# A norm's shift product behind the reciprocal, modulation chunks one place later, and a mixer chunk that runs on the raw residual

## The chip, the cores and the metric

The kernel runs on one core of a Trainium2 chip. The metric is the device time of one execution in microseconds, and lower is better. The kernel before was timed three times: 2920.65, 2921.87 and 2923.53 us, so its median is 2921.87 us.

## The reference

A sequence of 512 tokens of width 1024 goes through a first block of two hybrid layers and a second block of one mixer and one layer of experts, all in fp32.

```python
def hybrid_layer(x, c, ...):                       # twice
    sh_m, sc_m, g_m, sh_f, sc_f, g_f = split(c @ w_ada + b_ada, 6)
    h = rms_norm(x) * (1 + sc_m) + sh_m
    x_lru, q_down, kv_down, k_rope, gate_a, gate_b = split(h @ w_in)
    y_a = rg_lru(conv(x_lru), ...)                 # gates of 8 blocks, a scan over the tokens
    y_b = mla(q_down, kv_down, k_rope, ...)        # attention
    y = sigmoid(gate_a) * y_a + sigmoid(gate_b) * y_b
    x = x + g_m * (y @ w_out)
    h = rms_norm(x) * (1 + sc_f) + sh_f
    gate, up = split(h @ w_ffn_in, 2)
    return x + g_f * ((silu(gate) * up) @ w_ffn_out)

x = rms_norm(x, final_norm_g)                      # after the two layers
h = rmsnorm(x, norm1_g)                            # the mixer's norm, straight behind it
p = h @ w_in_2                                     # q, k, v, o, 8 gate columns, u
x = x + mixer(p) @ w_out_2                         # mLSTM and multi-scale pooling
x = x + moe_ffn(rmsnorm(x, norm2_g), ...)          # 32 experts, top 4
```

## The kernel before, in words

The residual X lies transposed in SBUF as 8 blocks of 128 columns by 512 tokens. Every large product is a row of *chunks*: SyncE loads 1 MB of weights into one of four RAW slots, ScalarE copies them rounded to WHI (`high`, L158), VectorE subtracts to get the rest, WLO (`low`, L168), and TensorE does each product three times (`split3`, L214 to 218: high by high, low by high, high by low). The activations are split in the same way into HH and HL. A chunk of 48 matmuls of 128x512 covers two blocks of 128 output columns. Each engine's program is one fixed list written by hand. On VectorE, `feed(n + 2)` ahead of a chunk's own work makes the WLO of the chunk two places on; what stands ahead of it in the list must end first.

A hybrid layer runs the chunks lru 0 to 3, q, kv, ga 0 to 3, gb 0 to 3, ukv, uq, out 0 to 3, then fi 0 to 10, fo 0 to 7, fi 11 to 21, fo 8 to 15 (fi and fo are the two products of the ffn). In layer 0 the chunks of the modulation (`c @ w_ada`) for both layers lie between them: VectorE multiplies such a chunk by c (L614 to 617, `ada`), and the lists `OWN_AFTER` (L91) and `NEXT_AFTER` (L92) name the chunk behind which each is loaded and worked. `feed` works it in its turn between the WLOs.

At a norm TensorE doesn't wait for the normalised rows. The first chunk behind it (lru 0 for the norm t = 0 of layer 1, fi 0 for t = 1; `unscaled`, L1079) works on the residual times the scale alone, split as each block of the residual comes (`raw_high` on ScalarE L378, `raw_low` on VectorE L651). The column sums of the squares are done by TensorE within it (`stat`, L1014, at block 2), ScalarE takes the root, VectorE the reciprocal (L685), TensorE spreads it over the partitions (`root`, L1031, at block 3), and VectorE then runs a loop over 8 blocks (`norm`, L679: L696 nt, L699 HL) for the chunks that follow. The finished raw product is multiplied by the spread reciprocal and gets the shift: `shifted` (L176 to 188), 8 operations of 128x256 on VectorE, multiplies the shift by the chunk's weights. Before, it stands ahead of the residual of out 3 (t = 1), or in layer 0's last ffn-out chunks (t = 0). The residual of an out chunk is added for both its blocks, then both squares are summed (L922), then both raw lows made.

The lru's gates of pair i (`gates`, L1102: 8 matmuls into four banks) follow lru chunk i+1, and a chain over ScalarE and VectorE (tanh L440, exp, scan) works on each pair.

At the end of layer 1 there is no such raw chunk. TensorE sums the squares of X and of X times the final gain (`stat(2)`, L1289; banks 4 and 5), two reciprocals are made (one of them from the other), both are spread (`root(0)`, `root(1)`, L2033), and VectorE's loop (L1826 to 1837) makes nh = X times gg times the spread reciprocal, and HL, while ScalarE makes HH (L1702). TensorE starts the mixer's first chunk pair (the gate columns and qk 0, L2063 to 2080) as these blocks arrive. Behind its loop VectorE scales X itself to the final norm's output (L1838 to 1841), and then comes `feed`, so the WLO of qk 1, the next chunk. The mixer's conv and heads (xpad L1715) follow on ScalarE and VectorE. The experts' stage behind the mixer isn't touched.

## Time and profile before

| | |
|---|---|
| three runs, median | 2921.87 us (2920.65 to 2923.53) |
| the profiled execution | 2924.61 us |
| its span, first to last instruction | 2922.9 us |
| mean granted TensorE clock | 0.981 |
| busy: TensorE, its weight loads | 2771.5 us (95%), 1659.6 us (57%) |
| busy: VectorE, ScalarE, GpSimd | 1557.5 us (53%), 971.2 us (33%), 115.1 us (4%) |
| idle of L216's matmuls ended by VectorE's WLO | 22.0 us |

A row of the timeline gives an instruction's start and length in us, its line, operation and tiles (out<-in), and in brackets the idle time of its engine just before it and what ended that. The clock is a share of full speed: 1.00 is 2.4 GHz and 0.50 is 1.2 GHz.

### The profile page before, as it was taken

To read this page: it belongs to the slowest core of one execution; us is meant where nothing else is said; L and a number is where in the kernel's file an instruction comes from. 1 tells how busy PE (TensorE), PEld (TensorE's weight loads), DVE (VectorE), ACT (ScalarE), POOL (GpSimd) and SP (SyncE) were. 2 spreads that over 40 slices of the span, in tenths; PEclk is the share of its full clock that TensorE was granted. 3 is DMA by queue.
4 is the path that set the end of the run, shared out by engine and by line. 5 is a ranking of instruction groups with operands and counts; after the bars stand their busy time and mean duration, and the time that the engine had idled before them with its cause. 6 is when DMAs were issued, how large, how long until landed. Compare 5 with 4: busy or idle time off the path is not lost.

```text
span 2922.9 us, 38902 instructions
## 1 busy us (share of the span) xinstructions
PE 2771.5 (95%) x12680; PEld 1659.6 (57%) x12680; DVE 1557.5 (53%) x3128; ACT 971.2 (33%) x1830; POOL 115.1 (4%) x171
## 2 busy tenths in 40 slices
PE   7899999999999999999999989999998999998998
PEld 5676678888778678888877763332322332321332
DVE  5894788876783566334385544343333333432435
ACT  4733442223563444222333322222222232222222
POOL 0000000000000003000010000000000000000002
PEclk8999999999999999999999979999999999999999
DMA  8261246764323026342323079789899779899898
GB/s 267 72 205 55 73 119 207 229 189 131 107 86 87 15 58 191 105 120 79 97 73 107 1 271 410 278 340 410 320 410 410 314 304 410 321 410 410 345 387 313
DMA packets 398913, 638.19 MB, mean 218 GB/s; under 512 B 34576, under 2 KB 284560, under 8 KB 398816
## 3 DMA queue, kind: packets, MB, share of 16 engines
q1 hardware_dynamic: 381024, 590.80, 56.2%
q0 software_dynamic: 9376, 31.14, 3.1%
q10 hardware_dynamic: 8416, 14.95, 1.5%
q8 instruction: 62, 1.02, 0.1%
q14 instruction: 35, 0.29, 0.0%
HBM read 610.79 MB, written 26.02 MB: 218 GB/s over the span
## 4 chain that ended last, share of the span: by engine, by line
PE 69%; DMA 9%; DVE 8%; ACT 5%; SPq 5%; issue 3%; POOL 0%; POOLq 0%; ACTq 0%; DVEq 0%
PE bank L2766 24%; PE bank L216 13%; PE bank L218 12%; PE bank L217 12%; DMA ring<-w_down 6%; SPq L2571 4%; DMA ring<-w_gate 2%; DVE WLO L168 2%; PE bank L1223 1%; PE bank L1224 1%; ACT WHI L158 1%; PE bank L1264 1%; PE bank L2760 1%; DVE acc L617 1%; PE bank L1257 0%
## 5 line engine op out<-in xcount | busy, mean ns | idle before, releaser
L2766 PE MATMUL bank<-ring,xT 128*64 128x512 f32 x3200 | 728.2, 597 | 24.7 <-DMA ring<-w_up 12.8
L216 PE MATMUL bank<-HH,WHI 128*128 128x512 f32 x1344 | 541.6, 403 | 29.2 <-DVE WLO L168 22.0
L218 PE MATMUL bank<-HH,WLO 128*128 128x512 f32 x1344 | 529.7, 394 | 0.0
L217 PE MATMUL bank<-HL,WHI 128*128 128x512 f32 x1344 | 529.7, 394 | 0.0
L2766 PEld LDWEIGHTS bank<-ring,xT 128*64 128x64 f32 x3200 | 220.6, 137 | 495.5 <-issue 365.1
L2766 PE MATMUL bank<-ring,hT 128*64 128x512 f32 x1600 | 369.8, 598 | 26.3 <-DMA ring<-w_down 25.7
L168 DVE TENSOR_TENSOR WLO<-RAW,WHI 128x2048 fp32r<-128x2048 f32 (+1 forms) x132 | 281.7, 2134 | 105.1 <-ACT WHI L158 104.9
L216 PEld LDWEIGHTS bank<-HH,WHI 128*128 128x128 f32 x1344 | 256.4, 191 | 92.7 <-DVE WLO L168 28.2
L217 PEld LDWEIGHTS bank<-HL,WHI 128*128 128x128 f32 x1344 | 257.0, 191 | 54.9 <-issue 2.9
L218 PEld LDWEIGHTS bank<-HH,WLO 128*128 128x128 f32 x1344 | 256.3, 191 | 55.0
L158 ACT ACTIVATE WHI<-RAW 128x2048 fp32r<-128x2048 f32 (+1 forms) x132 | 234.5, 1777 | 158.5 <-PE bank L218 127.7
L2766 PEld LDWEIGHTS bank<-ring,hT 128*64 128x64 f32 x1600 | 106.6, 136 | 273.0 <-issue 163.2
L2646 ACT ACTIVATE xr<-xg 32x128 f32<-32x128 f32 x785 | 240.2, 306 | 8.5
L2706 DVE SCALAR_TENSOR_TENSOR hh<-th,uc 32x128 f32<-32x128 f32 x784 | 221.7, 283 | 16.2
L2683 DVE TENSOR_SCALAR gc<-bank 128x512 f32<-128x512 f32 x50 | 34.6, 692 | 331.4 <-PE bank L2766 331.4
L2651 ACT ACTIVATE ysb<-bank 128x512 f32<-128x512 f32 x50 | 29.9, 597 | 466.7 <-PE bank L2766 466.7
L2688 DVE STREAM_TRANSPOSE xs<-xr 128x512 f32<-128x512 f32 (+1 forms) x50 | 35.1, 702 | 278.0 <-ACT xr L2646 278.0
L2642 ACT ACTIVATE th<-gc 128x512 f32<-128x512 f32 x50 | 31.5, 631 | 384.2 <-DVE gc L2683 384.2
L617 DVE SCALAR_TENSOR_TENSOR acc<-RAW,c,acc 128x256 f32<-128x256 f32 x280 | 135.8, 485 | 10.0
L216 PE MATMUL bank<-hidh,WHI 128*128 128x512 f32 x352 | 137.1, 389 | 0.0
L218 PE MATMUL bank<-hidh,WLO 128*128 128x512 f32 x352 | 136.9, 389 | 0.0
L217 PE MATMUL bank<-hidl,WHI 128*128 128x512 f32 x352 | 136.9, 389 | 0.0
(482 smaller groups left out, 2835.2 us busy)
## 6 DMA issues: line engine op xcount, KB each, us to landing
ring<-w_gate SPq DMA_DIRECT2D x256, 512.0 KB, 11.3
ring<-w_up SPq DMA_DIRECT2D x256, 512.0 KB, 15.5
ring<-w_down SPq DMA_DIRECT2D x256, 512.0 KB, 15.4
RAW<-w_ffn_in SPq DMA_DIRECT2D x88, 512.0 KB, 5.2
RAW<-w_ada SPq DMA_DIRECT2D x40, 1024.0 KB, 5.2
RAW<-w_in SPq DMA_DIRECT2D x37, 1024.0 KB, 5.5
RAW<-w_ffn_out SPq DMA_DIRECT2D x32, 704.0 KB, 4.6
expert_results<-ysb ACTq DMA_DIRECT2D x98, 128.0 KB, 5.5
```

Source lines behind the costliest of these rows:

```text
L158: act.activation(m["WHI"][:, L.w(n), 0:size], m["RAW"][:, L.raw(c), 0:size], ACT.Copy).then_inc(*L.sg.inc(L.hi, n))
L168: ins = v.tensor_tensor(m["WLO"][:, L.w(n), 0:size], m["RAW"][:, L.raw(c), 0:size], m["WHI"].bitcast(F32)[:, L.w(n), 0:size], ALU.subtract)
L216: pe.matmul(out, lhi, rhi, start=start, stop=False)
L217: pe.matmul(out, lhi, rlo, start=False, stop=False)
L218: return pe.matmul(out, llo, rhi, start=False, stop=stop)
L617: ins = v.scalar_tensor_tensor(acc, raw[:, k * 256:(k + 1) * 256], m["c"][:, k:k + 1], acc, ALU.mult, ALU.add)
L2571: return sp.dma_start(m["ring"][:, c, :], w[:, MOE_CHUNKS[c][1], :])
L2646: ins = act.activation(by_features(m["xr"], *piece), by_rows(m["xg"], *piece), ACT.Copy)
L2683: v.tensor_scalar(gc, b[0][:], SWIGLU_LIMIT, 0.5, ALU.min, ALU.mult).then_inc(*done("gc"))
L2688: v.transpose(m["xs"][:, 0:w], m["xr"][:, 0:w]).then_inc(*done("xs"))
L2706: ins = v.scalar_tensor_tensor(by_features(m["hh"], *piece), by_rows(m["th"], *piece), 1.0, by_rows(m["uc"], *piece), ALU.add, ALU.mult)
L2766: ins = pe.matmul(out[halves(h), :], xT[:, k % 4, halves(k // 4)], m["ring"][:, c, h * 512:(h + 1) * 512], start=False, stop=k == KD - 1)
```

## The change

- The modulation chunks of layer 0 that lay behind fi 1 to 4 lie behind fi 2 to 5, and those of layer 1 behind fi 6 to 10, fo 0 to 7 and fi 11 to 21.
- `shifted` stands in VectorE's `norm`, behind the reciprocal and ahead of the wait for the spread, for all three norms that use it.
- In the out chunks VectorE adds the residual of one block, then its square sum and the raw low of the block before, and only then the next block.
- In layer 1 the gates of pair 0 are issued between the two groups of lru 2, those of pair 1 behind it and those of pair 2 behind lru 3.
- At the end of layer 1 the raw HH and HL are made too, with the scale gg = final gain times norm1 gain. For that a small DMA loads the norm1 gain during layer 1, and VectorE multiplies gg there. The gate and qk 0 chunk works on these raw blocks; the sums of both squares stand in it at block 2 and the spread of the product of the two reciprocals at block 4. The spread of the first reciprocal comes behind the chunk. VectorE's loop copies the spread vector at block 4 and at block 6 multiplies the gate and the qk 0 results by it (`scaled`). qk 1 becomes the chunk that follows the normalised blocks one by one, and ScalarE's HH copy of a block waits for the raw chunk's use of it.

```diff
@@ -88,8 +88,8 @@
-OWN_AFTER = [("kv", 0)] + [("ga", i) for i in range(4)] + [("gb", i) for i in range(4)] + [("out", i) for i in range(3)] + [("fi", j) for j in range(1, 5)]
-NEXT_AFTER = [("fi", j) for j in range(5, NF)] + [("fo", j) for j in range(KD)] + [("fi", NF + j) for j in range(1, NF)]
+OWN_AFTER = [("kv", 0)] + [("ga", i) for i in range(4)] + [("gb", i) for i in range(4)] + [("out", i) for i in range(3)] + [("fi", j) for j in range(2, 6)]
+NEXT_AFTER = [("fi", j) for j in range(6, NF)] + [("fo", j) for j in range(KD)] + [("fi", NF + j) for j in range(NF)]
...
@@ -290,6 +290,9 @@
+        if (kind, i) == ("fi", NF) and L.prev:
+            sp.wait_ge(*sg.event("acc", FIRST_GROUP["fi", 2]))
+            sp.dma_start(m["n1"][:], W["vecs2"][:, V2_N1:V2_N1 + KD]).then_inc(*sg.inc("vec_in", "n1", n=16))
...
@@ -377,10 +380,12 @@
-        of, scale = (after.sg, 8) if t == 2 else (sg, 32)
+        of, scale = (after.sg, m["mod"][:, 8:16]) if t == 2 else (sg, m["mod"][:, 32:40])
+        if t == 2 and L.prev:
+            of, scale = sg, m["gg"]
-            act.wait_ge(*of.event("scale", t % 2))
-        act.activation(HH[:, k, :], X[:, k, :], ACT.Copy, scale=m["mod"][:, scale + k:scale + k + 1]).then_inc(*sg.inc("act_hi", ("x", (t, k))))
+            act.wait_ge(*of.event("scale", 2 if of is sg and t == 2 else t % 2))
+        act.activation(HH[:, k, :], X[:, k, :], ACT.Copy, scale=scale[:, k:k + 1]).then_inc(*sg.inc("act_hi", ("x", (t, k))))
...
@@ -587,14 +592,12 @@
-                    if not L.prev:
-                        raw_high(2, jj - 1)
+                    raw_high(2, jj - 1)
-    if not L.prev:
-        raw_high(2, KD - 1)
+    raw_high(2, KD - 1)
...
@@ -650,9 +653,9 @@
-        scale = 8 if t == 2 else 32
+        scale = m["gg"] if t == 2 and L.prev else mod[:, 8:16] if t == 2 else mod[:, 32:40]
-        v.scalar_tensor_tensor(HL[:, k, :], X[:, k, :], mod[:, scale + k:scale + k + 1], f(HH)[:, k, :],
+        v.scalar_tensor_tensor(HL[:, k, :], X[:, k, :], scale[:, k:k + 1], f(HH)[:, k, :],
...
@@ -683,6 +686,7 @@
         v.reciprocal(m["rc"][:], m["rc"][:]).then_inc(*sg.inc("dve_out", ("rc", t), also=[("rc", t)]))
+        shifted(v, m, L, W_INDEX["fi" if t else "lru", 0], t, sg)
...
@@ -922,25 +926,24 @@
-    def residual(kind, i, count, gain, also=()):
+    def residual(kind, i, count, gain, also=(), which=(0,)):
-        for j in range(count):
+        for j in which:
-    first = W_INDEX["fi", 0]
-            shifted(v, m, L, first, 1, sg)
-        residual("out", i, 2, 16, [("x", None)])
-        for k in (2 * i - 1, 2 * i):
+        for j in range(2):
+            residual("out", i, 2, 16, [("x", None)], (j,))
+            k = 2 * i + j - 1
...
@@ -973,25 +976,27 @@
+            if half and L.prev:
+                v.wait_ge(*sg.event("vec_in", "n1"))
+                v.tensor_tensor(m["gg"][:], vec[:, V_FIN:V_FIN + KD], m["n1"][:], ALU.mult).then_inc(*sg.inc("dve_out", "gg", also=[("scale", 2)]))
+                v.wait_ge(*sg.event("scale", 2))
-                    shifted(v, m, after, 0, 0, sg)
-                    if jj and not L.prev:
+                    if jj:
-    if not L.prev:
-        raw_low(2, KD - 1)
+    raw_low(2, KD - 1)
...
@@ -1153,9 +1150,12 @@
+            elif i == 2:
+                dense("lru", 2, between=lambda: gates(0))
+                gates(1)
-                dense("lru", i)
-            gates(i - 1)
+                dense("lru", 3)
+                gates(2)
...
@@ -1699,6 +1700,7 @@
+            act.wait_ge(*sg.event("raw_done", k))
...
@@ -1708,10 +1710,9 @@
-                for j in range(2):
+                for j in range(2 if i else 0):
-                    if i:
-                        act.wait_ge(*sg.event("pre", 2 * i + j - 2))
+                    act.wait_ge(*sg.event("pre", 2 * i + j - 2))
...
@@ -1822,8 +1818,31 @@
+        v.wait_ge(*sg.event("gains"))
+        v.tensor_scalar(vec[:, V2_HN:V2_HN + 4], vec[:, V2_HN:V2_HN + 4], 0.5, None, ALU.mult).then_inc(*sg.inc("mix_dve"))
+        v.wait_ge(*sg.last("mix_dve"))
+
+        def scaled():
+
+            rstd, gl0 = m["nt"][:, 0, :], m["gl"][:, 0, :]
+            g = MIX_FIRST["gate", 0]
+            v.wait_ge(*sg.event("rstd"))
+            v.wait_ge(*sg.event("acc", g))
+            for t in range(NT):
+                q = slice(32 * t, 32 * t + 32)
+                ins = v.tensor_tensor(gl0[q, :], b[g % 4][q, 0:P], rstd[q, t * P:(t + 1) * P], ALU.mult)
+            ins.then_inc(*sg.inc("mix_free_dve", also=[("free", g)]))
+            for j in range(2):
+                g = MIX_FIRST["qk", 0] + j
+                v.wait_ge(*sg.event("acc", g))
+                v.tensor_tensor(m["xpad"][:, j, 3:3 + S], b[g % 4][:], rstd, ALU.mult).then_inc(*sg.inc("mix_free_dve", also=[("free", g)]))
+
+            if k == 4:
+                v.tensor_copy(m["nt"][:, 0, :], b[5][:]).then_inc(*sg.inc("mix_out_dve", also=[("rstd", None)]))
+            if k == 6:
+                scaled()
...
@@ -1873,9 +1892,9 @@
-                v.wait_ge(*sg.event("acc", g))
-                v.tensor_scalar(gl(0), b[g % 4][:, 0:P], vec[:, V2_GB:V2_GB + 1], None, ALU.add).then_inc(*sg.inc("mix_free_dve", also=[("free", g)]))
+                v.tensor_scalar(gl(0), gl(0), vec[:, V2_GB:V2_GB + 1], None, ALU.add).then_inc(*sg.inc("mix_dve"))
+                v.wait_ge(*sg.last("mix_dve"))
...
@@ -2030,8 +2049,17 @@
-        root(0)
-        root(1)
+        def sums():
+
+            prev, k = L.prev.sg, KD - 1
+            pe.wait_ge(*prev.event("summed", (2, k - 1)))
+            column_sums(pe, b[4][:, 0:NT], m["sums"], one, True, False)
+            pe.wait_ge(*prev.event("act_sq", (2, k)))
+            column_sums(pe, b[4][:, 0:NT], m["sq"][:, k % 2, :], one, False, True).then_inc(*prev.inc("pe_step", also=[("sums", 2)]))
+            pe.wait_ge(*prev.event("summed", ("g", k - 1)))
+            column_sums(pe, b[5][:, 0:NT], m["sumg"], one, True, False)
+            pe.wait_ge(*prev.event("act_sq", ("g", k)))
+            column_sums(pe, b[5][:, 0:NT], m["sqg"][:, k % 2, :], one, False, True).then_inc(*prev.inc("pe_step", also=[("sq_used", (2, k)), ("stat", 2)]))
...
@@ -2065,7 +2093,11 @@
-                    pe.wait_ge(*sg.event("hl", k))
+                    if k == 2:
+                        sums()
+                    if k == 4:
+                        root(1)
+                    pe.wait_ge(*L.prev.sg.event("xl", (2, k)))
...
@@ -2076,11 +2108,24 @@
-                            ins.then_inc(*sg.inc("mix_pe", also=[("acc", g + 1 + j), *([("w_used", n + 1)] if j else [])]))
+                            ins.then_inc(*sg.inc("mix_pe", also=[("acc", g + 1 + j), *([("w_used", n + 1), ("raw_done", k)] if j else [])]))
+                        elif j:
+                            ins.then_inc(*sg.inc("mix_pe", also=[("raw_done", k)]))
+                root(0)
+            if (kind, i) == ("qk", 1):
+                outs = [bank(g), bank(g + 1)]
+                for k in range(KD):
+                    pe.wait_ge(*sg.event("hl", k))
+                    for j in range(2):
+                        c = k * 256 + j * P
+                        ins = split3(pe, outs[j][:], hi[:, c:c + P], lo[:, c:c + P], HH[:, k, :], HL[:, k, :], k == 0, k == KD - 1)
+                        if k == KD - 1:
+                            ins.then_inc(*sg.inc("mix_pe", also=[("acc", g + j), *([("w_used", n)] if j else [])]))
+                continue
```

## Rows read from the trace of the kernel before

**Rows 1.** The page, part 1: busy time, share of the span, instructions of each engine.

```profile
PE 2771.5 (95%) x12680; PEld 1659.6 (57%) x12680; DVE 1557.5 (53%) x3128; ACT 971.2 (33%) x1830; POOL 115.1 (4%) x171
```

**Rows 2.** Timeline, VectorE, 384 to 421: start us, us, instruction, [idle before <- releaser].

```profile
384.77 3.61 DVE L184 SCALAR_TENSOR_TENSOR acc<-RAW,mod,acc 128x256 f32<-128x256 f32 x7
...
397.36 1.28 DVE L696 TENSOR_TENSOR nt<-X,bank 128x512 f32<-128x512 f32 x2 [3.29 <-PE bank L230]
...
413.25 0.35 DVE L614 TENSOR_SCALAR acc<-RAW,c 128x256 f32<-128x256 f32 x1
...
418.09 2.28 DVE L168 TENSOR_TENSOR WLO<-RAW,WHI 128x2048 fp32r<-128x2048 f32 x1
```

**Rows 3.** Timeline, TensorE, 391 to 421.

```profile
391.62 1.05 PE L223 MATMUL bank<-K,sums 128*128 128x1 f32 x8 [2.17 <-DVE sums L922]
...
420.43 0.80 PE L216 MATMUL bank<-HH,WHI 128*128 128x512 f32 x1 [4.67 <-DVE WLO L168]
```

**Rows 4.** Windows of layers 0 and 1: stretch, length, engines' busy us (instructions), clock, DMA.

```profile
394.00:398.00 4.00, 4.00 (x16) 3.52 (x15) 0.71 (x3) 0.00 (x0) 0.00 (x0) 0.57 0.69 168
420.00:425.00 5.00, 4.57 (x11) 3.61 (x12) 4.05 (x9) 2.92 (x3) 0.00 (x0) 0.50 1.03 316
...
1440.00:1450.00 10.00, 10.00 (x45) 8.26 (x44) 3.89 (x5) 2.51 (x3) 0.00 (x0) 1.00 0.60 193
```

**Rows 5.** Timelines of VectorE, TensorE, ScalarE, 769 to 865 (layer 1's lru and ga chunks).

```profile
769.65 1.28 DVE L696 TENSOR_TENSOR nt<-X,bank 128x512 f32<-128x512 f32 x2 [3.39 <-PE bank L230]
...
785.15 2.29 DVE L168 TENSOR_TENSOR WLO<-RAW,WHI 128x2048 fp32r<-128x2048 f32 x1 [1.04 <-ACT WHI L158]
...
790.41 5.28 PE L1111 MATMUL bank<-xc,lruw 128*128 128x512 f32 x8 [2.45 <-DVE xc L789]
...
795.73 0.69 ACT L440 ACTIVATE tr<-bank,hb 128x512 f32<-128x512 f32 x1 [0.66 <-PE bank L1111]
...
820.76 3.59 PE L1111 MATMUL bank<-xc,lruw 128*128 128x512 f32 x8
...
864.56 0.50 PE L216 MATMUL bank<-HH,WHI 128*128 128x512 f32 x1 [4.10 <-DVE WLO L168]
```

**Rows 6.** Timeline, TensorE, 1102 to 1109 (layer 1's norm behind out).

```profile
1102.70 1.05 PE L223 MATMUL bank<-K,sums 128*128 128x1 f32 x8 [0.41 <-DVE sums L922]
...
1107.45 1.17 PE L230 MATMUL bank<-K,rc 128*128 128x128 f32 x8
```

**Rows 7.** Timeline, TensorE, 1465 to 1537 (end of layer 1, mixer's start).

```profile
1465.89 1.05 PE L223 MATMUL bank<-K,sums 128*128 128x1 f32 x8 [1.45 <-DVE sums L922]
...
1469.49 3.66 PE L230 MATMUL bank<-K,rc 128*128 128x128 f32 x16
1475.54 0.42 PE L2071 MATMUL bank<-HH,RAW 128*32 128x128 f32 x8 [2.39 <-DVE HL L1836]
...
1483.57 0.43 PE L2071 MATMUL bank<-HH,RAW 128*32 128x128 f32 x8
...
1485.72 0.42 PE L2071 MATMUL bank<-HH,RAW 128*32 128x128 f32 x8
...
1494.30 0.39 PE L216 MATMUL bank<-HH,WHI 128*128 128x512 f32 x1
...
1536.93 0.38 PE L216 MATMUL bank<-WHI,HH 128*128 128x256 f32 x1 [1.83 <-ACT xpad L1715]
```

**Rows 8.** Timeline, VectorE, 1457 to 1493 (the same stretch).

```profile
1457.08 0.75 DVE L931 SCALAR_TENSOR_TENSOR X<-bank,mod,X 128x512 f32<-128x512 f32 x1 [5.53 <-PE bank L218]
...
1473.18 1.41 DVE L1831 SCALAR_TENSOR_TENSOR nh<-X,gg,bank 128x512 f32<-128x512 f32 x2 [2.42 <-PE bank L230]
...
1484.89 5.35 DVE L1840 SCALAR_TENSOR_TENSOR X<-X,vec,bank 128x512 f32<-128x512 f32 x8
1490.15 2.28 DVE L168 TENSOR_TENSOR WLO<-RAW,WHI 128x2048 fp32r<-128x2048 f32 x1
...
1492.94 0.35 DVE L1877 TENSOR_SCALAR gl<-bank,vec 128x128 f32<-128x128 f32 x1 [0.51 <-PE bank L2071]
```

More of the change, by code:

```diff
@@ L1016, in stat @@
         k = KD - 1
-        both = t == 2 and L.l == DEPTH - 1 and sg is L.sg
         pe.wait_ge(*sg.event("summed", (t, k - 1)))
         column_sums(pe, b[4][:, 0:NT], m["sums"], one, True, False)
-        if both:
-            pe.wait_ge(*sg.event("summed", ("g", k - 1)))
-            column_sums(pe, b[5][:, 0:NT], m["sumg"], one, True, False)
         pe.wait_ge(*sg.event("act_sq", (t, k)))
         ins = column_sums(pe, b[4][:, 0:NT], m["sq"][:, k % 2, :], one, False, True)
-        if both:
-            ins.then_inc(*sg.inc("pe_step", also=[("sums", t)]))
-            pe.wait_ge(*sg.event("act_sq", ("g", k)))
-            ins = column_sums(pe, b[5][:, 0:NT], m["sqg"][:, k % 2, :], one, False, True)
         ins.then_inc(*sg.inc("pe_step", also=[("sq_used", (t, k)), ("stat", t)]))
@@ L1288, in layer_pe @@
             ada_columns("fo", i)
-    if L.l == DEPTH - 1:
-        stat(2)
 START_SIGNALS = "st_x0 st_x1 st_x2 st_x3 st_k st_mask st_c st_pos st_dve st_xt st_ev st_eva st_sq st_root st_ang"
@@ L1446, in tensors @@
             at("beta", o / KB, [P, 4])
+            at("gg", o / KB, [P, KD])
+        if name == "nm":
+            at("n1", o / KB, [P, KD])
         if name == "mx":
@@ L1807, in feed @@
                 fed[0] += 1
-        v.wait_ge(*sg.event("gains"))
-        v.tensor_scalar(vec[:, V2_HN:V2_HN + 4], vec[:, V2_HN:V2_HN + 4], 0.5, None, ALU.mult).then_inc(*sg.inc("mix_dve"))
-        v.wait_ge(*sg.last("mix_dve"))
-        v.tensor_tensor(m["gg"][:], vec[:, V2_FIN:V2_FIN + KD], vec[:, V2_N1:V2_N1 + KD], ALU.mult).then_inc(*sg.inc("mix_dve"))
-        v.wait_ge(*sg.last("mix_dve"))
         v.wait_ge(*sg.event("root", 0))
@@ L2253, in mix_tensors @@
     o = tail
-    for name, shape in (("vec2", [P, NV2]), ("gg", [P, KD]), ("tri", [P, P]), ("inv", [P, 16]), ("gcol", [P, 32]), ("st6", [P, 4, 6]), ("mv", [P, 16, 2]), ("dnc", [P, 16]), ("vv", [P, 16]), ("rs16", [P, 16]),
+    for name, shape in (("vec2", [P, NV2]), ("tri", [P, P]), ("inv", [P, 16]), ("gcol", [P, 32]), ("st6", [P, 4, 6]), ("mv", [P, 16, 2]), ("dnc", [P, 16]), ("vv", [P, 16]), ("rs16", [P, 16]),
                         ("wr", [P, KD, EXPERTS]), ("brow", [P, EXPERTS])):
```

## The prediction

> **What bounds the kernel now.** I read the page first: TensorE is busy 95% of the span [rows 1], so only time in which it waits, or runs at its lower clock, can go. The page names the waits on VectorE's WLO as the largest in the chunked stages, so I then read TensorE's timeline at each norm that the change touches, and VectorE's and ScalarE's beside it, to see what ended each wait. The reader is to see five places.
> 1. Layer 0, out to fi: TensorE waits 2.17 us for the square sums, and 4.67 us for the WLO of fi 2 [rows 3]. That WLO stands behind a modulation chunk on VectorE [rows 2]. Around both waits the granted clock falls: 0.57 in 394 to 398, 0.50 in 420 to 425 [rows 4].
> 2. Layer 0 to 1 and the lru: TensorE waits 2.45 for xc, runs pair 0's gates in 5.28 against 3.59 for a later pair, ScalarE's tanh follows at once, and behind the lru TensorE waits 4.10 for a WLO [rows 5].
> 3. Layer 1, out to fi: the wait for the sums is only 0.41 [rows 6].
> 4. Layer 1 to mixer: the last ffn matmul ends 1.45 ahead of 1465.89, at 1464.44, and the first mixer chunk starts at 1475.54 after sums and two spreads [rows 7].
> 5. Mixer: qk 1 starts at 1494.30, straight after the WLO of qk 1 (1490.15 + 2.28 = 1492.43) [rows 7, 8], and at 1536.93 TensorE waits 1.83 for ScalarE's xpad [rows 7].
>
> **Part 1, layer 0 out to fi: -8.5.** With blocks added singly and the product gone from ahead of out 3, the sums no longer end last: stat starts near 391.62 - 2.17 = 389.45. The product costs 7 operations in 3.61 and one of 0.35 [rows 2], with their gaps about 4.0. It now stands in the 3.29 us in which VectorE waited for the spread [rows 2], so 0.7 of it sticks out: the loop starts 2.2 earlier by the sums and 0.7 later by the product, 1.5 ahead of 397.36. The modulation chunk between fi 0's turn and the WLO of fi 2 took 418.09 - 413.25 = 4.84 [rows 2] and moves one place on. So that WLO runs at 413.25 - 1.5 = 411.75 to 414.0, and fi 2 starts at 414.0 instead of 420.43: **-6.4**. TensorE itself was free at 420.43 - 4.67 = 415.76 and will be at about 413.5, so it waits some 0.5 instead of 4.67. The stretch at 0.50 lost half of its 4.57 busy us, 2.3; I take **-2.1**, as a short wait stays. Bounds: -6.4 with the low clock kept, -9.5 if the first low stretch goes too (4 x 0.43 = 1.7, but stat keeps its single-column matmuls there). What is late next is the WLO of fi 3: VectorE now has 4.84 + 2.28 = 7.1 of work per chunk beside the silu, and TensorE's chunk takes 48 / 45 x 10 = 10.7 [rows 4], so 3.6 is left for the rest; the modulation chunk that comes to fi 11 is covered in the same way. The moved loads go through SyncE's queue one chunk later, and the RAW slot of fi 0 comes free later, with the DMA share at 1.03 in that stretch [rows 4]; the transfers' distance of two chunks covers it.
>
> A rule of the clock bears on the second term. The row shows 0.50 behind the 4.67 wait and 1.00 in an unbroken stretch [rows 3, 4]. The Trainium skill (TensorE: Matmul & The Clock Gate, "HAM oscillation — how this bites in real kernels") says that a wait between bursts of matmuls can put the engine back to its lower level each time. By that rule the wait of 12 us which part 4 opens costs another 2.1 on qk 1; if nothing hid it, the sum would be +3.4 instead of the +1.3 below, by the row of a steady clock it stays.
>
> **Part 2, layer 0 to 1 and the lru: +1.15.** Here the product moves into the 3.39 wait ahead of VectorE's loop [rows 5], so the loop is some 0.35 later after what TensorE gains by the earlier sums, and the WLO of lru 2 (785.15 + 2.29 = 787.44) as well: lru 2 starts at about 787.8. Pair 0's gates now stand behind its first 24 matmuls (5.4) and run at the full clock in 3.6 [rows 5]: 787.8 + 5.4 + 3.6 = 796.8 against 790.41 + 5.28 = 795.7. TensorE itself saves its 2.45 wait and 1.7 of slow gates. But pair 0's tanh begins at 795.73, straight behind the gates, and heads a chain over ScalarE and VectorE whose end is the WLO that TensorE awaits for 4.10 at 864.56 [rows 5]. So TensorE's saving ends in that wait and the head's delay shows: 0 to +2.
>
> **Part 3, layer 1 out to fi: +0.2.** The sums' wait of 0.41 goes [rows 6], the product sticks out by 0.7 over a cover that I take as in layer 0: 0.66 - 0.41 = 0.25; 0 to +1.
>
> **Part 4, layer 1 to mixer: +8.5.** In the last ffn-out chunks ScalarE gets 8 more raw highs and VectorE 8 raw lows of about 0.75; VectorE idles 5.53 ahead of a block's residual add [rows 8], so they cost nothing (if they did, 0.75 on the last). ScalarE loses two copies and gains none on the path. The raw chunk starts at 1464.44 instead of 1475.54: TensorE has 11.1 us less of a gap. But two things hang on the spread, and that comes *later*: ahead of it now stand four steps of the chunk at 1485.72 - 1483.57 = 2.15, the sums (1465.89 to 1469.49 = 3.60), one spread of 1.17 [rows 6, 7], and one stretch of low clock behind the sums, 1.7 as at 394 to 398 [rows 4]. The root and the reciprocals run beside two of the steps. So the loop starts at 1464.44 + 8.60 + 3.60 + 1.70 + 1.17 = **1479.5** against 1473.18 [rows 8]: +6.3 (without the low clock +4.6, with a doubled one +8).
> From the loop's start to the end of qk 1's WLO VectorE took 1492.43 - 1473.18 = 19.25 (loop 11.7, X's scaling 5.35, WLO 2.28) [rows 8]. It gets the spread's copy and two products of 128x512 (0.7 each) and four products of a quarter of the partitions. No row shows such a quarter; 128x128 takes 0.35 [rows 8], and I take 0.16 to 0.35, together 2.7 to 3.5, less what falls into the loop's own gaps: +2.8. The WLO of qk 1 ends at 1479.5 + 19.25 + 2.8 = 1501.5, and qk 1, which must have it, starts there: +7.2 against 1494.30. TensorE ends the raw chunk and the second spread at 1464.44 + 17.2 + 3.6 + 1.7 + 2.3 = 1489.3 and waits some **12 us**: the gap has moved from ahead of this chunk to behind it. VectorE's gate work then comes 1501.5 - 1492.43 = 9.1 later, less the 0.51 wait for the bank [rows 8] that it no longer has: +8.5. The xpad wait of 1.83 [rows 7] says that this chain, not TensorE, sets the time by 1536.93, and what TensorE loses more on qk 1's clock lies in that wait. The rest of the mixer and the experts shift: +6.5 to +10.5.
>
> **Sum.** -6.4 - 2.1 + 1.15 + 0.2 + 8.5 = **+1.35** on the profiled execution's 2924.61, so 2926.0. That execution lies 2.7 above the median of the runs, so I predict **2923**. With the bounds of the parts the likeliest case alone runs from 2917 to 2928.
>
> **Rivals.**
> B, faster: the early start of the raw chunk decides. qk 1 follows at 1489.3 instead of 1494.30, -5.0, and with the other parts (-8.5 + 1.35) -12.15: 2909.7. For it speaks the widest TensorE gap of the stretch [rows 7]; against it VectorE's order, X's scaling ahead of the WLO [rows 8]. It would also come in part if the conv and heads make up the delay by 1536.93.
> C, slower: the low clock holds from the sums to the end of the raw chunk. Place: steps 2 to 7 at twice 2.15. The loop starts another 2 x 2.15 - 1.7 + 0.7 (a spread of 3.66 / 2 instead of 1.17 [rows 6, 7]) = 3.3 later, and the product with qk 0's banks, due in VectorE's list 8.8 to 9.5 us after the loop's start, finds them only after 4 x 4.3 = 17.2: +8.4. Total +11.7 on the sum, so 2921.87 + 1.35 + 11.7 = 2934.9. It decides from the point at which the last four steps take over 2.4 each, for at full clock they take 8.6 and the product has under 1 us to spare. Against it: the low stretches seen last 4 to 5 us [rows 4].
> D, slower: the moved modulation chunk does not clear fi 2, because the product or the next chunk's WLO takes its place; then only the 2.3 at the sums is gained: -2.3 + 1.15 + 0.2 + 8.5 = +7.55, so 2929.4. For it: the product is 4.0 of new work between reciprocal and loop; against: the 4.84 of the modulation chunk alone are more than the 4.67 that TensorE waited [rows 2, 3].
>
> **How the numbers follow.** Likeliest 0.62, B 0.15, C 0.12, D 0.08, others 0.03. What a measurement of this kernel can tell from no change is 0.2%, 5.8 us: 2916.0 to 2927.7. Of the likeliest, 0.55 lies within, 0.04 below and 0.03 above. Faster 0.15 + 0.04 + 0.01 = 0.20; slower 0.12 + 0.08 + 0.03 + 0.01 = 0.24; within 0.56. Leaving out the outer part of B and of C gives 2912 to 2932.
>
> **What would show it.** Part 1: fi 2 of layer 0 starts about 6 us earlier in the trace with a wait under 1 us, and no 0.50 stretch follows. Part 2: gates of pair 0 in 3.6, tanh behind them about 1 us later in relation to the layer's start, and a wait for the WLO of about 4 or more still ahead of ga 1. Part 3: the spread's wait in VectorE's loop gone, fi 2 unmoved. Part 4: L2071's first row straight behind the last ffn matmul, the loop L1831 some 15 us behind it, and TensorE waiting about 12 us for VectorE's WLO ahead of qk 1. The prediction is wrong if that wait is under 5 us, if the distance from the last ffn matmul to the xpad wait is shorter than before, or if fi 2's wait stays.

## The result, and where the time went

The changed kernel takes 2928.36 us in the median of 15 runs (2924.69 to 2932.57), the kernel before 2921.87 (2918.46 to 2924.22, 15 runs). The ratio is 1.0021 with the 95% interval [1.0014, 1.0028]: slower by 6.5 us. The profiled execution took 2930.13 us with a span of 2928.4 (before 2924.61 and 2922.9).

To place the difference I cut each trace at two rows of TensorE that every version has, the start of layer 1's last ffn-out matmul and that of the first expert matmul, and at the last matmul of all:

| us, from the timelines | to the last ffn-out matmul | from there to the experts | experts | last matmul |
|---|---|---|---|---|
| before | 1464.06 | 273.57 | 1176.64 | 2914.27 |
| after | 1458.62 | 283.87 | 1177.94 | 2920.43 |
| difference | -5.4 | +10.3 | +1.3 | +6.2 |

So the layers gained, and the mixer took back twice as much. The experts' stage isn't touched; over the fourteen traces of this study it took 1175.7 to 1178.5, so its +1.3 is variation.

**Layer 0, out to fi.** VectorE's timeline of the changed kernel, answering to [rows 2]:

```profile
391.01 0.18 DVE L688 RECIPROCAL rc<-rc 128x4 f32<-128x4 f32 x1 [1.88 <-ACT rc L393]
...
391.46 3.61 DVE L184 SCALAR_TENSOR_TENSOR acc<-RAW,mod,acc 128x256 f32<-128x256 f32 x7
394.99 1.28 DVE L700 TENSOR_TENSOR nt<-X,bank 128x512 f32<-128x512 f32 x2
...
410.85 2.29 DVE L168 TENSOR_TENSOR WLO<-RAW,WHI 128x2048 fp32r<-128x2048 f32 x1
```

and TensorE's, answering to [rows 3]:

```profile
388.83 0.94 PE L223 MATMUL bank<-K,sums 128*128 128x1 f32 x8
...
413.19 0.50 PE L216 MATMUL bank<-HH,WHI 128*128 128x512 f32 x1 [1.91 <-DVE WLO L168]
```

The wait for the sums is gone, the WLO of fi 2 no longer stands behind a modulation chunk, and fi 2 starts 7.24 us earlier. But the loop (L700) follows the product without any idle time in front: not the spread but the product releases it now, and TensorE, ahead of VectorE, waits 1.91 us for the WLO.

The windows of the changed kernel (stretch, length, busy us of the engines with their instructions, granted clock, DMA share, GB/s; those of before are [rows 4]):

```profile
393.00:397.00 4.00, 4.00 (x19) 3.30 (x18) 3.14 (x6) 1.25 (x2) 0.00 (x0) 1.00 0.13 38
412.70:417.70 5.00, 4.51 (x13) 3.59 (x14) 4.05 (x9) 2.92 (x3) 0.00 (x0) 0.66 0.71 197
1119.00:1125.00 6.00, 5.17 (x16) 4.09 (x17) 4.19 (x4) 2.95 (x4) 0.00 (x0) 0.72 0.64 177
1463.00:1467.60 4.60, 4.60 (x34) 4.56 (x32) 0.18 (x1) 0.27 (x1) 0.00 (x0) 0.78 0.01 0
1467.60:1474.00 6.40, 6.40 (x45) 4.34 (x46) 0.75 (x5) 0.30 (x1) 0.00 (x0) 0.62 0.00 0
1497.00:1502.00 5.00, 4.87 (x12) 3.85 (x13) 2.81 (x4) 2.09 (x2) 4.63 (x6) 0.50 0.75 237
```

The low stretch behind the sums of layer 0 is gone (1.00), the one behind fi 2's wait is milder but stays (0.66 instead of 0.50). The other windows are read below.

**The lru.** TensorE, answering to [rows 5]:

```profile
785.47 3.59 PE L1108 MATMUL bank<-xc,lruw 128*128 128x512 f32 x8
...
857.91 0.71 PE L216 MATMUL bank<-HH,WHI 128*128 128x512 f32 x1 [4.63 <-DVE WLO L168]
```

Pair 0's gates run in 3.59 without the 2.45 us wait in front, and TensorE reaches the end of the lru earlier; there it waits 4.63 instead of 4.10. Against before it is 8.0 us ahead at 447.57. The gates end at 789.06 instead of 795.69, 6.63 ahead, and at ga 1, the row above, the lead is 6.65.

**Layer 1, out to fi.** VectorE:

```profile
1097.64 0.18 DVE L688 RECIPROCAL rc<-rc 128x4 f32<-128x4 f32 x1 [1.88 <-ACT rc L393]
...
1098.09 3.61 DVE L184 SCALAR_TENSOR_TENSOR acc<-RAW,mod,acc 128x256 f32<-128x256 f32 x7
1101.62 1.28 DVE L700 TENSOR_TENSOR nt<-X,bank 128x512 f32<-128x512 f32 x2
```

and TensorE, answering to [rows 6]:

```profile
1095.46 0.95 PE L223 MATMUL bank<-K,sums 128*128 128x1 f32 x8
...
1098.65 1.05 PE L230 MATMUL bank<-K,rc 128*128 128x128 f32 x8
...
1119.83 0.50 PE L216 MATMUL bank<-HH,WHI 128*128 128x512 f32 x1 [1.92 <-DVE WLO L168]
```

The same pattern: no wait for the sums, a new wait of 1.92 at fi 2, and the clock at 0.72 behind it. Before, fi 2 started without a wait:

```profile
1126.87 0.50 PE L216 MATMUL bank<-HH,WHI 128*128 128x512 f32 x1
```

So fi 2's first matmul is 7.04 us ahead; behind the low stretch, at the last ffn-out matmul, 5.44 are left, of 6.65 at ga 1.

**Layer 1 to mixer.** TensorE, answering to [rows 7]:

```profile
1458.93 0.43 PE L2103 MATMUL bank<-HH,RAW 128*32 128x128 f32 x8
...
1463.18 0.94 PE L223 MATMUL bank<-K,sums 128*128 128x1 f32 x8
...
1474.04 1.05 PE L230 MATMUL bank<-K,rc 128*128 128x128 f32 x8
...
1483.59 1.05 PE L230 MATMUL bank<-K,rc 128*128 128x128 f32 x8
1497.13 0.80 PE L216 MATMUL bank<-HH,WHI 128*128 128x512 f32 x1 [12.50 <-DVE WLO L168]
...
1541.55 0.38 PE L216 MATMUL bank<-WHI,HH 128*128 128x256 f32 x1 [0.82 <-ACT xpad L1716]
```

and VectorE, answering to [rows 8]:

```profile
1475.20 1.41 DVE L1850 SCALAR_TENSOR_TENSOR nh<-X,gg,bank 128x512 f32<-128x512 f32 x2 [6.21 <-PE bank L230]
...
1489.53 5.35 DVE L1859 SCALAR_TENSOR_TENSOR X<-X,vec,bank 128x512 f32<-128x512 f32 x8
1494.79 2.29 DVE L168 TENSOR_TENSOR WLO<-RAW,WHI 128x2048 fp32r<-128x2048 f32 x1
1496.99 1.67 DVE L1896 TENSOR_SCALAR gl<-gl,vec 128x128 f32<-128x128 f32 x1
```

The raw chunk starts straight behind the last ffn matmul. The spread stands 10.9 us behind the first sum (1474.04 - 1463.18), and the loop waits for it; behind the loop come X's scaling and only then the WLO of qk 1. TensorE stands still for 12.50 us. The 11.1 us gap ahead of the chunk has become a longer one behind it.

### The profile page after: what moved, and what is told of

The parts are those of the page before. It is cut to its first block, busy times and chain, and to the rows that moved or that the text cites. A ratio compares the mean times of both kernels' runs of the same rounds, so it can differ in the third digit from the quotient of the medians.

```text
span 2928.4 us, 38935 instructions
## 1 busy us (share of the span) xinstructions
PE 2768.4 (95%) x12680; PEld 1653.8 (56%) x12680; DVE 1565.6 (53%) x3143; ACT 975.7 (33%) x1836; POOL 115.8 (4%) x171
## 4 chain that ended last, share of the span: by engine, by line
PE 70%; DMA 12%; DVE 7%; ACT 5%; SPq 3%; issue 2%; POOL 0%; POOLq 0%; ACTq 0%; DVEq 0%
PE bank L2811 23%; PE bank L216 13%; PE bank L217 13%; PE bank L218 13%; DMA ring<-w_down 7%; SPq L2616 3%; DMA ring<-w_up 2%; DMA ring<-w_gate 2%; DVE WLO L168 1%; PE bank L1223 1%; PE bank L1264 1%; PE bank L1224 1%; ACT WHI L158 1%; PE bank L2805 1%; PE bank L1257 0%
```

## The experiments

The theory tested first: the layers gain and the mixer loses; what sets the mixer is the order of VectorE's list, not TensorE's pause. Each figure below is a median, with the ratio to runs of the kernel before on the same chip. The same cuts as above for each trace, to read the verdicts by:

| us | to the last ffn-out matmul | from there to the experts |
|---|---|---|
| e1 layers only | 1456.99 | 275.14 |
| e2 mixer only | 1463.98 | 282.37 |
| e3 qk 1 split early | 1458.87 | 279.11 |
| e4 gates at the old place | 1460.60 | 281.34 |
| e5 X scaled late | 1458.89 | 278.67 |
| e6 e5 and old gates | 1458.80 | 276.45 |
| e7 modulation chunks only | 1456.88 | 272.94 |
| e8 product back | 1456.01 | 283.89 |
| e9 three parts of the layers | 1456.97 | 273.46 |
| e10 e6 with early sums | 1457.84 | 273.77 |
| e11 e6 with GpSimd later | 1459.50 | 275.85 |
| e12 e10's mixer, e9's layers | 1454.13 | 272.91 |

Equal code spreads over 2.8 us in the first column (e4, e6, e10, e11 have the same layers: 1457.84 to 1460.60) and over 2.5 in the second (after, e2, e4, e8 have the same mixer: 281.34 to 283.89), so a difference of that size between two traces says nothing by itself.

**e1: the layers' parts without the mixer's**, and **e2: the mixer's part without the layers'.** The first, against the changed kernel:

```diff
-                    raw_high(2, jj - 1)
+                    if not L.prev:
+                        raw_high(2, jj - 1)
...
-                    if k == 2:
-                        sums()
-                    if k == 4:
-                        root(1)
-                    pe.wait_ge(*L.prev.sg.event("xl", (2, k)))
+                    pe.wait_ge(*sg.event("hl", k))
...
```

and so on through the mixer's hunks of the diff.

> All of the change in the two layers (modulation chunks one place later, product behind the reciprocal, blocks singly, gates later), the mixer as before. Theory: the layers gain 5.5 to 6 us, as TensorE in the changed kernel's trace is 5.67 ahead from fi 2 of layer 1 to the last ffn matmul, and nothing behind takes it back: 2916 us. Rival: the gain is absorbed by a later wait, in the mixer's conv chain or the experts' stage: 2920 to 2922.

Measured: 2918.45, ratio 0.9989 [0.9980, 0.9998].

The second, against the changed kernel, with the lists, the out loop and the gates of before:

```diff
-        shifted(v, m, L, W_INDEX["fi" if t else "lru", 0], t, sg)
...
+            shifted(v, m, L, first, 1, sg)
...
+                    shifted(v, m, after, 0, 0, sg)
...
```

> Only the mixer's first chunk on the raw residual; the layers' own stages as before. Theory: the mixer part alone costs what the trace shows between the last ffn matmul (-5.6) and the mixer's heads (+7.1), less what comes back later, 10 to 12.5 us: 2932 to 2934. Rival: it costs only the predicted 8.5, the rest being the layers' and the experts' drift: 2930.

Measured: 2931.51, ratio 1.0029 [1.0018, 1.0040].

The two add up: -3.1 and +10.0 (both against 2921.53) are +6.9, against +6.5 for the whole change. The layers' gain is between what theory and rival gave. (The lead of 5.67 in the theory is 5.44: it was read against a row of before that stands 1.4 us ahead of fi 2.) By the traces it is 7.1 (1464.06 to 1456.99); the profiled execution of before, at 2924.61, was itself 2.7 above its median, and that of e1 0.5, so a trace of before shows more to gain than its median run has.

**e3: qk 1's weights split while both engines wait for the spread.**

```diff
@@ ScalarE, behind the second root
+        feed(2)
         for k in range(KD):
             act.wait_ge(*sg.event("h", k))
...
@@ VectorE
+        feed(2)
         v.wait_ge(*sg.event("spread", 1))
```

> The changed kernel with one thing moved: the split of qk 1's weights (WHI and WLO) stands ahead of the loops, in the time in which ScalarE and VectorE wait for the spread, so qk 1 no longer waits for it. Theory (VectorE's list is the bound): TensorE's 12.5 us pause goes or moves, but the time falls only by the 2.3 us of the WLO that leaves VectorE's list behind the scaling of X: 2926. Rival (TensorE's pause and the half clock behind it are the loss): 2914 to 2916.

Measured: 2926.87, ratio 1.0017 [1.0008, 1.0026]; 1.5 below the changed kernel, near the theory's 2.3, though the two intervals overlap, and far from the rival's 12 to 14. TensorE's timeline of this run:

```profile
1485.18 0.47 PE L216 MATMUL bank<-HH,WHI 128*128 128x512 f32 x1 [0.26 <-DVE gl L1834]
...
1502.41 0.79 PE L216 MATMUL bank<-HH,WHI 128*128 128x512 f32 x1 [6.07 <-DVE WLO L168]
```

qk 1 starts 12 us earlier, and half of the pause comes back as 6.07 ahead of qk 2. At the wait for v TensorE is 0.8 us ahead of the changed kernel (1550.94 against 1551.74), at the heads' first row 1.9 (1565.17 against 1567.11). So the pause was a symptom.

**e4: gates at their old place.**

```diff
-            elif i == 2:
-                dense("lru", 2, between=lambda: gates(0))
-                gates(1)
             else:
-                dense("lru", 3)
-                gates(2)
+                dense("lru", i)
+            gates(i - 1)
```

> The changed kernel with layer 1's gates at their old place, behind the lru chunk that follows each pair. Theory: pair 0's gates head a chain over ScalarE and VectorE that ends in the wait ahead of ga 1; at their old place that chain starts about 1.2 us earlier: 2927, and ga 1 starts about 1.2 us earlier in the trace. Rival: TensorE's own time decides there, then the old place with its wait for xc costs 1 to 3.6 us: 2929 to 2932.

Measured: 2925.44, ratio 1.0009 [1.0000, 1.0018]. The median is 2.9 lower, with overlapping intervals, yet ga 1 starts at 858.23 in its trace against 857.91, in a run that was 0.8 to 1.1 us later by 150. So the trace gives at most 1 us to the gates, and where the rest of the 2.9 lies is open; the four traces with these layers and old gates reach the last ffn-out matmul at 1459.2 in the mean, the three with new gates (after, e3, e5) at 1458.8. Inconclusive beyond this: the new place is no gain.

**e5: X's scaling behind the scans, with e3's edit**, and **e6: that with the old gates.**

```diff
-        v.wait_ge(*sg.event("spread", 0))
-        for k in range(KD):
-            v.scalar_tensor_tensor(X[:, k, :], X[:, k, :], vec[:, V2_FIN + k:V2_FIN + k + 1], b[4][:],
-                                   ALU.mult, ALU.mult).then_inc(*sg.inc("mix_out_dve", also=[("x1", k)]))
...
             elif kind == "v" and not i:
                 scans()
+                v.wait_ge(*sg.event("spread", 0))
+                for k in range(KD):
+                    v.scalar_tensor_tensor(X[:, k, :], X[:, k, :], vec[:, V2_FIN + k:V2_FIN + k + 1], b[4][:],
+                                           ALU.mult, ALU.mult).then_inc(*sg.inc("mix_out_dve", also=[("x1", k)]))
```

> The changed kernel with the early split of qk 1's weights, and the scaling of X (8 operations, 5.35 us on VectorE) moved from behind VectorE's loop to behind the scans of the v stage, where VectorE waits for transfers. Theory (VectorE's list is the bound from the loop to the heads): the gate and conv work starts 5.35 earlier still than with the early split alone; of that 3 to 5 us reach the end, as the scaling now stands ahead of the WLO of a later chunk: 2921 to 2924. Rival (the list isn't the bound; what is left is TensorE's own time and its clock): no further gain, 2926 to 2927.

Measured: 2921.85, ratio 0.9996 [0.9987, 1.0005].

> The same as e5_x1_late, with the gates of layer 1 at their old place as well. Theory: the two gains add, e5's time less 1 to 3 us: 2919 to 2922. Rival: the gates' gain is lost in the mixer, the same as e5.

Measured: 2919.84, ratio 0.9988 [0.9979, 0.9997].

Another 5.0 us for e5, nearly what X's scaling takes. The traces show where: TensorE is 4.7 us ahead of e3 at the gates' rows product (1514.64 against 1519.31) and at the wait for v (1546.29 against 1550.94), and still 4.0 at 1638.62. So VectorE's list is the bound up to the heads. Behind them e5's trace loses most of this again (278.67 against 279.11 in the table), which the median doesn't show; that is left open. e6 is 2.0 lower still, as its theory had it, but the intervals overlap, and in its trace the way from the first of the mixer's sums to the spread, equal code, took 9.30 us instead of 10.86. So a gain by the old gates isn't shown.

In e5's trace VectorE's conv, now earlier, meets GpSimd's work on the expert biases. VectorE:

```profile
1494.99 0.48 DVE L1905 TENSOR_SCALAR qk<-xpad,vec 128x512 f32<-128x512 f32 x1
...
1496.93 0.75 DVE L1909 SCALAR_TENSOR_TENSOR qk<-xpad,vec,qk 128x512 f32<-128x512 f32 x1
1497.71 2.85 DVE L1911 SCALAR_TENSOR_TENSOR qk<-xpad,vec,qk 128x512 f32<-128x512 f32 x1
...
1503.14 2.29 DVE L1911 SCALAR_TENSOR_TENSOR qk<-xpad,vec,qk 128x512 f32<-128x512 f32 x1
```

and GpSimd beside it:

```profile
1498.35 1.66 POOL L1683 TENSOR_TENSOR bf<-bf,bt 128x768 f32<-128x768 f32 x1
...
1503.20 1.67 POOL L1683 TENSOR_TENSOR bf<-bf,bt 128x768 f32<-128x768 f32 x1
```

One operation takes 0.75 alone and 2.85 or 2.29 beside GpSimd's subtraction.

**e7: only the modulation chunks moved**, against the kernel before:

```diff
-OWN_AFTER = ... + [("fi", j) for j in range(1, 5)]
-NEXT_AFTER = [("fi", j) for j in range(5, NF)] + ... + [("fi", NF + j) for j in range(1, NF)]
+OWN_AFTER = ... + [("fi", j) for j in range(2, 6)]
+NEXT_AFTER = [("fi", j) for j in range(6, NF)] + ... + [("fi", NF + j) for j in range(NF)]
```

> The kernel before with nothing but the modulation chunks of layer 0 one place later. Theory: the modulation chunk alone held fi 2, so TensorE's 4.67 us wait goes and 1 to 2 us of the half clock behind it: 2915 to 2917, as much as all of the layers' changes or more. Rival: the product ahead of out 3 still holds the WLO of fi 2 and only 2 to 3 us are gained: 2919.

Measured: 2916.46, ratio 0.9977 [0.9968, 0.9986]. The theory's figure, and by the medians 2 us better than all the layers' parts together, though the two intervals overlap. fi 2 starts at 415.54 with no wait in front, and its window is at full clock:

```profile
415.00:420.00 5.00, 5.00 (x24) 3.97 (x23) 4.05 (x9) 2.92 (x3) 0.00 (x0) 1.00 0.71 198
```

The changed kernel starts fi 2 2.35 us earlier than this, and then does 13 matmuls instead of 24 in a window of the same length, at 0.66.

**e8: the product back at its old places, blocks singly as in the change.**

```diff
-        shifted(v, m, L, W_INDEX["fi" if t else "lru", 0], t, sg)
         v.wait_ge(*sg.event("spread", t))
...
+        if i == 3:
+            shifted(v, m, L, W_INDEX["fi", 0], 1, sg)
         for j in range(2):
...
                     low(v, m, after, 0, True)
+                    shifted(v, m, after, 0, 0, sg)
```

> The changed kernel with the shift's product back at its old places (ahead of out 3's residual, and in layer 0's last ffn-out chunk), blocks still added singly. Theory: in layer 0 the wait for the sums comes back (about 2 us, and 1 to 2 of clock), in layer 1 fi 2 is reached without the new wait of 1.92 and its low clock, so the two about cancel: 2927 to 2930. Rival: the product behind the reciprocal is what delays everything behind both norms, then 3 us are gained: 2925.

Measured: 2925.12, ratio 1.0005 [0.9996, 1.0014]: my theory missed, the rival's 3 us are there, at the edge of the noise. VectorE in layer 1:

```profile
1098.53 0.18 DVE L688 RECIPROCAL rc<-rc 128x4 f32<-128x4 f32 x1 [0.87 <-ACT rc L393]
1100.62 1.28 DVE L699 TENSOR_TENSOR nt<-X,bank 128x512 f32<-128x512 f32 x2 [1.92 <-PE bank L230]
```

This is the cover that the product was moved into: 1.92 us between reciprocal and loop. In the changed kernel the loop starts 1101.62 - 1097.82 = 3.8 behind the reciprocal's end, in e8 1.92. In layer 0 e8 pays the wait for the sums again (2.26) and starts fi 2 2.7 later than the changed kernel; in layer 1 its sums start 0.9 later (1096.33 against 1095.46), fi 2 1.0 earlier and without a wait, and a few matmuls on it is 2.6 ahead. So 3.5 us are gained within layer 1's norm.

**e9: three parts of the layers** (modulation chunks, single blocks, the product behind the reciprocal in layer 0's second norm alone); the lists are those of e7, the blocks those of the change, and the product is:

```diff
+        if t and not L.prev:
+            shifted(v, m, L, W_INDEX["fi" if t else "lru", 0], t, sg)
...
+        if i == 3 and L.prev:
+            shifted(v, m, L, W_INDEX["fi", 0], 1, sg)
```

> The kernel before with three parts of the change: the modulation chunks one place later, the blocks added singly, and the product behind the reciprocal only in layer 0's norm ahead of fi (where the modulation had kept VectorE busy). Gates, mixer and the other two products as before. Theory: the gain of the modulation's move (5.9 in the run with it alone) and of the sums' wait of layer 0 (1 to 2.5) add, and what the product and the gates cost elsewhere is not paid: 2914 to 2915.5. Rival: the 5.9 is all there is to be had in the layers, 2916 to 2917.

Measured: 2915.75, ratio 0.9980 [0.9971, 0.9989]. The rival: no better than e7. Its sums start 1.75 earlier than e7's and fi 2 1.40, behind a wait of 1.91, and a few matmuls on (418.58 in e7, 418.75 here) the lead is gone. What is saved ahead of fi 2 comes back as a wait and a low clock there.

**e10: e6 with the sums at block 1, the spread at block 2.**

```diff
-                    if k == 2:
+                    if k == 1:
                         sums()
-                    if k == 4:
+                    if k == 2:
                         root(1)
...
-            if k == 6:
+            if k == KD:
                 scaled()
```

> e6 (early split of qk 1, late scaling of X, gates at their old place) with the sums at block 1 and the spread at block 2 of the raw chunk (two blocks earlier for the spread), and the product with the reciprocal's spread at the end of VectorE's loop. Theory (the late spread sets VectorE's loop and with it the conv chain): the loop starts about 4 us earlier; its last block is then held by the raw chunk's end, so 1.5 to 2 us reach the gate work and the end: 2918. Rival (the chain is set elsewhere): as e6, 2919.8.

Measured: 2918.60, ratio 0.9984 [0.9975, 0.9993]; 1.2 below e6, on the theory's side, though the two intervals overlap. VectorE:

```profile
1468.71 1.40 DVE L1849 SCALAR_TENSOR_TENSOR nh<-X,gg,bank 128x512 f32<-128x512 f32 x2
...
1483.72 0.28 DVE L1891 TENSOR_SCALAR gl<-gl,vec 128x128 f32<-128x128 f32 x1
```

The loop starts at 1468.71, 5.0 earlier than in e6 (1473.75; 1475.20 in the changed kernel), 1.0 of it from the layers, and the way from the last ffn-out matmul to the experts is 273.77, that of the kernel before. So moving the split, the scaling and the sums takes back the whole loss of the mixer; how much each of the three brings is less sure.

**e11: e6 with GpSimd's work behind the last conv.**

```diff
-        pool.wait_ge(*sg.event("hl", KD - 1))
+        pool.wait_ge(*sg.event("pre", 7))
```

> e6 with GpSimd's split of the expert biases started behind the last conv instead of behind the last HL of the mixer's norm. Theory: beside GpSimd's work VectorE's conv operations take 1.0 to 2.9 us instead of 0.75, some 5 us in all in the trace of the late scaling; without that the conv chain is 3 to 5 us earlier, and 2 to 4 reach the end, less what the same work now costs beside the scans: 2916 to 2918. Rival: the slow operations are not GpSimd's doing, or the chain has slack: 2920.

Measured: 2922.91, ratio 1.0007 [0.9998, 1.0017]: 3 us slower than e6, the rival's side in the time. But neither of its reasons holds: all conv operations of this kind take 0.75 in the trace, and TensorE's rows product (L2144) comes 6.0 us earlier than in e6, of which 0.8 is the loop's earlier start. VectorE then shows what took it back:

```profile
1552.46 0.07 DVE L1922 MEMSET v<- 128x16 f32 x1
1559.65 0.09 DVE L1924 MEMSET upad<- 128x32 f32 x1 [7.11 <-DMA bias_terms<-bt]
```

A memset of the pooling's buffer, whose place the biases hold until they are stored, now waits 7.11 us, and the heads start with it.

**e12: e10's mixer on e9's layers**, against e10:

```diff
-        shifted(v, m, L, W_INDEX["fi" if t else "lru", 0], t, sg)
+        if t and not L.prev:
+            shifted(v, m, L, W_INDEX["fi" if t else "lru", 0], t, sg)
...
+        if i == 3 and L.prev:
+            shifted(v, m, L, W_INDEX["fi", 0], 1, sg)
...
+                    shifted(v, m, after, 0, 0, sg)
```

> e10's mixer with the layers of e9 (product behind the reciprocal only in layer 0 ahead of fi). Theory: the two add: e10 less 3 us, about 2915, no better than e9 with the old mixer. Rival: a raw first chunk with a repaired order beats the old mixer: 2911 to 2913.

Measured: 2912.46, ratio 0.9962 [0.9949, 0.9976], from five runs: better than both kernels, by 9.2 us than before and by 15.9 than the changed one. The median is the rival's figure and lies below e7 and e9 too. But its interval overlaps theirs, and its mixer takes 272.91 against 272.94 and 273.46 with the old one; the lead of its trace stands at the last ffn-out matmul (1454.13 against 1456.97 in e9), ahead of the mixer. So a gain by the new mixer itself, once its order is mended, isn't shown.

## Why the prediction came out as it did

The forecast was 2923 with no clear change; 2928.36 lies inside the range, 0.7 above the bound of no change (2927.7), and 0.4 above the likeliest case's own range: it is the room for rivals C and D that holds it. The mechanisms were those forecast; sizes were off, all to the same side, and the sum is +6.2 in the traces instead of +1.35, with 1.3 of it in the experts' stage. One of the signs named was missed: fi 2's wait was to be under 1 us and is 1.91, and in layer 1 there is a new one of 1.92.

- **Part 1, -8.5; measured -8.0** (455.60 to 447.57). The modulation chunk was indeed the whole of fi 2's wait (e7). The split was wrong: -7.24 at fi 2's start instead of -6.4, as the product stuck out but the sums came 2.8 earlier, and only 0.8 from the clock instead of 2.1, since a wait of 1.91 is left and the window stands at 0.66. That the total came near is luck: the two errors cancel. The trace of before also holds more than the median run: e7 gains 5.9 in the medians.
- **Part 2, +1.15; measured +1.4** by the rows at ga 1 (-8.03 to -6.65), with the larger wait of 4.63 there that was forecast. The lead is already 6.63 at the end of pair 0's gates, so the loss is that of the head, as forecast; that the chain behind it carries it to ga 1 is argued, and e4 doesn't separate it from variation.
- **Part 3, +0.2; measured +1.2** (6.65 to 5.44). The step that failed is "the product sticks out by 0.7 over a cover that I take as in layer 0". That cover of 3.29 [rows 2] was measured in a stretch at 0.57 [rows 4], where TensorE's six matmuls ahead of the spread were slow. In all ten traces in which layer 0's sums don't wait, the clock stays at 1.00 and the spread stands 3.19 behind the first sum, instead of 3.80 before. Layer 1's cover is then 1.92 (e8), and the product sticks out by 2. The change shortened the wait that it was meant to hide in. In layer 1 the old order doesn't always have the long cover either: before it is 3.26 at a clock of 0.67 from the sums to the spread, in e7, with the same wait of 0.41 for the sums, 1.91 at 1.00.
- **Part 4, +8.5; measured +10.1** at the xpad wait (1536.93 to 1541.55 is +4.62, from -5.5 at the chunk's start), +10.3 at the experts, and in four traces with the changed order (after, e2, e4, e8) 282.9 in the mean against 273.8 in four with the old (before, e1, e7, e9): +9.1. The qk 1 pause was 12.50 (forecast: about 12) and the stretch from the loop's start to the end of the WLO 1497.08 - 1475.20 = 21.9 (forecast 22.05). The loop started 1475.20 - 1458.93 = 16.3 behind the chunk's start instead of 1479.5 - 1464.44 = 15.1. The term behind this is the low clock, taken as 1.7 from one window: in this trace the sums took 4.53 (1463.18 to 1467.71) instead of 3.60 and the two steps behind them 6.33 (to 1474.04) instead of 4.30, together 3.0. That is rival C in part; the matmuls were back at full speed by 1472.9, ahead of the spread. But it is no fixed cost of the order. In e4, which has the same mixer, the sums and the two steps ran at full clock:

```profile
1465.10:1473.00 7.90, 7.90 (x78) 6.66 (x78) 0.93 (x6) 0.56 (x2) 0.00 (x0) 1.00 0.01 1
```

The way from the first sum to the spread, equal in order, took 7.79 us there and in e11, 9.3 in e2 and e6, and 10.9 in after, e3, e5 and e8. The mean of the eight lies 1.9 above 7.79, so 1.7 was a fair size, and the changed kernel's trace is at the slow end. Without any low clock there the mixer still takes 281.34 (e4), so the loss is that of the order. And the 0.51 that the gate add was to gain was lost: it took 1.67, beside GpSimd's first subtraction, instead of 0.35 [rows 8], and 0.28 in e10, ahead of GpSimd's work.

- **Rival B** (the early start decides) fell with e3: with qk 1 freed, TensorE gained 12 us at one row and 1.5 in the end. **Rival D** is there in part: 1.91 of the 4.67 us of wait stays, but fi 2 starts 7.24 earlier.
- The rule on the clock: the window behind the 12.50 wait stands at 0.50. The Trainium skill's statement (TensorE: Matmul & The Clock Gate, "HAM oscillation — how this bites in real kernels") agrees with it. TensorE lost 2.9 us there (+2.83 at 1497.13, +5.75 at 1503.22), and by the xpad wait, 0.82 instead of 1.83, the time at that row was VectorE's and ScalarE's again.

Open: which part of the 2.9 us of e4 belongs to the gates. The heads' first matmuls (1568 to 1572) take 1.8 us more in the changed kernel's trace and in e2's than in e4's and e8's. First the changed kernel, then e4:

```profile
1568.14 2.04 PE L2184 MATMUL bank<-rnm,K 4*128 4x512 f32 x2 [0.38 <-DVE gcol L1932]
1566.64 1.09 PE L2181 MATMUL bank<-rnm,K 4*128 4x512 f32 x2 [0.38 <-DVE gcol L1929]
```

The granted clock in 1566 to 1574 is 0.63 and 0.79. Why it fell in two of these four traces is open.

## What to carry to other kernels

A gap of one engine ahead of a step isn't gained by starting the step early, if what the next step needs is made by another engine whose list got longer ahead of it: follow that list to the next release before counting. A wait that is to hide added work has to be measured as it will be after the change; here it was 3.29 us at a granted clock of 0.57 and 1.92 at full clock. Take a change of several parts apart: two lists were worth 5.9 us, the rest together cost 12.

## What was not expected of the hardware

- In the changed kernel's trace a stretch of sums (32 matmuls of one column) and the chunk steps behind it ran at 0.78 and 0.62 though TensorE was busy all the time (4.60 of 4.60, 6.40 of 6.40); the same order ran at 1.00 in e4 and e11. A wait of 1.9 us was followed by 0.66 and 0.72: 13 matmuls where full clock did 24.
- VectorE's operation with two SBUF inputs of 128x512 took 2.85 and 2.29 instead of 0.75 beside one GpSimd subtraction of 1.66 (e5), and 0.75 throughout without it (e11). The Trainium skill (GPSIMD Engine Reference, "Key points") says that GpSimd shares SBUF interfaces with VectorE and that VectorE's instructions with two SBUF inputs contend with it; the rows agree and give the size.
